# Padded rows in place of one fixed address residue for the split activations of an 18-stage network kernel

### Which function is being tuned?

```python
x = first_block(x, ...)    # 2 x [swiglu FFN, mixer of three attentions, swiglu FFN], norm
x = second_block(x, ...)   # FFN, conv, FFN, FFN, stick-breaking attention, FFN, norm
x = third_block(x, ...)    # NSA attention, PEER, FoX attention, PEER, norm
# FFN:   silu(x @ w_gate) * (x @ w_up) @ w_down          1024 -> 2816 -> 1024
# PEER:  h = gelu(u . x) for all 128*128 experts, gate * h summed with v
```

### What was edited?

`RESIDUE` and `LEAD` go. The chunks get a pitch larger than their content: `h_parts` and `early_parts` 2T + 16 words (2112 bytes, 64 more than before), `hidden_parts` 2T + 4 words (2064 bytes, 16 more). The two parts of a chunk stay 1024 bytes apart. The tensors start wherever the allocation comes to.

```diff
-HIDDEN_W = FC * 2 * T
-RESIDUE = 240
-LEAD = RESIDUE % 32 // 4
+H_ROW = 2 * T + 16
+HIDDEN_ROW = 2 * T + 4
+H_W = DC * H_ROW
+HIDDEN_W = FC * HIDDEN_ROW
+
+
+def by_chunks(flat, row):
+
+    return flat.rearrange("p (c r) -> p c r", r=row)[:, :, 0:2 * T].rearrange("p c (a t) -> p c a t", a=2)
...
-        at += (RESIDUE - 4 * LEAD - at) % 512
-        self.h = sbuf("h_parts", LEAD + DC * 2 * T, F32R)[:, LEAD:].rearrange("p (c a t) -> p c a t", a=2, t=T)
-        at = -(-at // 64) * 64
+        self.h = by_chunks(sbuf("h_parts", H_W, F32R), H_ROW)
         self.consts = sbuf("consts", CONST_W)
         self.vectors = sbuf("vectors", VEC_W)

-        room_end = end - (end - RESIDUE) % 512
-        self.room_words = (room_end - at) // 4
-        self.early = sbuf("early_parts", LEAD + DC * 2 * T, F32R, at + (RESIDUE - 4 * LEAD - at) % 512)[:, LEAD:].rearrange("p (c a t) -> p c a t", a=2, t=T)
+        self.room_words = (end - at) // 64 * 16
+        room_end = at + 4 * self.room_words
+        self.early = by_chunks(sbuf("early_parts", H_W, F32R, at), H_ROW)
         self.room = sbuf("room", self.room_words)
-        self.hidden = sbuf("hidden_parts", LEAD + HIDDEN_W, F32R, room_end - 4 * (LEAD + HIDDEN_W))[:, LEAD:].rearrange("p (c a t) -> p c a t", a=2, t=T)
+        self.hidden = by_chunks(sbuf("hidden_parts", HIDDEN_W, F32R, room_end - 4 * HIDDEN_W), HIDDEN_ROW)
...
-    assert k.taken <= k.room_words - DC * 2 * T
+    assert k.taken <= k.room_words - DC * HIDDEN_ROW
...
-    k.taken = DC * 2 * T + P
+    k.taken = H_W
...
-    k.taken = k.room_words - 4 * 2 * T
+    k.taken = k.room_words - 4 * HIDDEN_ROW
     v.seconds.append(k.carve(BATCH, NKEYS))
+    k.taken = k.room_words - 2 * HIDDEN_ROW
     v.staged = k.carve(2, BATCH, NKEYS // 2)
```

More of the change, by code:

```diff
@@ L585, in peer_views @@
     v.seconds = [k.carve(BATCH, NKEYS)]
-    assert k.taken <= k.room_words - 4 * 2 * T
+    assert k.taken <= k.room_words - 4 * HIDDEN_ROW
     k.taken = mark
     v.returned = k.carve(RETURNS, BATCH, NKEYS // 2)
-    k.taken = k.room_words - 4 * 2 * T
+    k.taken = k.room_words - 4 * HIDDEN_ROW
     v.seconds.append(k.carve(BATCH, NKEYS))
+    k.taken = k.room_words - 2 * HIDDEN_ROW
     v.staged = k.carve(2, BATCH, NKEYS // 2)
```

### Where does the old version spend its time?

One profiled execution on the slowest core, in us unless ns is written; L12 is line 12 of the kernel. 1 busy time (PEld: TensorE's weight loads), 2 busy tenths in 40 slices (PEclk: granted clock), 3 DMA queues, 4 the chain that ended last, 5 costly groups with the idle time before them and its releaser, 6 DMA issues.

```text
span 4194.8 us, 78481 instructions
## 1 busy us (share of the span) xinstructions
PE 3968.2 (95%) x34162; PEld 3841.2 (92%) x34162; DVE 2775.5 (66%) x4108; ACT 1881.4 (45%) x2336; POOL 172.7 (4%) x212
## 2 busy tenths in 40 slices
PE   7989999999998999989989999899999999899999
PEld 7978999899996999979987899899998899889998
DVE  5566665665655657556545799944856699974765
ACT  4445444454443545454435544344445544334443
POOL 0011000110000000010013100000000000000000
PEclk9999999899999999999988999999999999999999
DMA  5534555345454455534541354455754455345754
GB/s 207 194 113 142 194 188 196 112 151 191 170 193 144 171 191 191 181 107 156 192 175 41 132 197 162 145 190 191 261 191 152 140 176 197 137 164 195 250 202 151
DMA packets 118630, 716.57 MB, mean 171 GB/s; under 512 B 13952, under 2 KB 19728, under 8 KB 37008
## 3 DMA queue, kind: packets, MB, share of 16 engines
q1 hardware_dynamic: 90864, 660.64, 44.7%
q10 hardware_dynamic: 26400, 43.28, 3.0%
q0 software_dynamic: 1024, 7.64, 0.5%
HBM read 690.38 MB, written 21.13 MB: 170 GB/s over the span
## 4 chain that ended last, share of the span: by engine, by line
PE 75%; DVE 15%; ACT 5%; DMA 2%; issue 2%; ACTq 1%; DVEq 0%; SPq 0%
PE psum L649 23%; PE psum L650 22%; PE psum L651 22%; DVE slab_low L1873 5%; ACT slab_high L1394 3%; DVE room L2498 2%; DVE room L2495 1%; PE psum L1039 1%; DMA peer_gates<-room 1%; DVE room L2519 1%; DVE room L2513 1%; DVE h_parts L2156 1%; PE psum L1022 1%; PE psum L1052 1%; ACT room L1642 1%
## 5 line engine op out<-in xcount | busy, mean ns | idle before, releaser
L1873 DVE TENSOR_TENSOR slab_low<-slab,slab_high 128x2048 fp32r<-128x2048 f32 x622 | 1424.3, 2290 | 866.8 <-ACT slab_high L1394 864.4
L649 PE MATMUL psum<-h_parts,slab_high 128*128 128x256 f32 x5632 | 1584.1, 281 | 55.5 <-DVE h_parts L2156 45.0
L1394 ACT ACTIVATE slab_high<-slab 128x2048 fp32r<-128x2048 f32 x630 | 1191.3, 1891 | 914.1 <-PE psum L651 786.4
L650 PE MATMUL psum<-h_parts,slab_high 128*128 128x256 f32 x5632 | 1563.9, 278 | 0.0
L651 PE MATMUL psum<-h_parts,slab_low 128*128 128x256 f32 x5632 | 1563.8, 278 | 0.0
L649 PEld LDWEIGHTS psum<-h_parts,slab_high 128*128 128x128 f32 x5632 | 1071.2, 190 | 76.2 <-issue 48.5
L649 PE MATMUL psum<-hidden_parts,slab_high 128*128 128x256 f32 x3840 | 1068.2, 278 | 25.2 <-DVE hidden_parts L2527 9.7
L650 PEld LDWEIGHTS psum<-h_parts,slab_high 128*128 128x128 f32 x5632 | 1071.1, 190 | 2.6 <-issue 2.4
L651 PEld LDWEIGHTS psum<-h_parts,slab_low 128*128 128x128 f32 x5632 | 1070.3, 190 | 0.0
L650 PE MATMUL psum<-hidden_parts,slab_high 128*128 128x256 f32 x3840 | 1061.7, 276 | 0.0
L651 PE MATMUL psum<-hidden_parts,slab_low 128*128 128x256 f32 x3840 | 1061.5, 276 | 0.0
(11 more groups left out here) (322 smaller groups left out, 3292.8 us busy)
## 6 DMA issues: line engine op xcount, KB each, us to landing
slab<-in_up SPq DMA_DIRECT2D x176, 1024.0 KB, 4.8
slab<-in_keys_up SPq DMA_DIRECT2D x128, 1024.0 KB, 4.8
slab<-in_keys_down SPq DMA_DIRECT2D x128, 1024.0 KB, 4.8
slab<-in_down SPq DMA_DIRECT2D x88, 1024.0 KB, 4.8
slab<-in_w_in SPq DMA_DIRECT2D x16, 1024.0 KB, 4.8
slab<-in_wq SPq DMA_DIRECT2D x16, 1024.0 KB, 4.8
peer_gates<-room ACTq DMA_DIRECT2D x64, 256.0 KB, 2.1
room<-peer_gates ACTq DMA_DIRECT2D x64, 256.0 KB, 4.7
```

Source lines behind the costliest of these rows:

```text
L649: nc.tensor.matmul(out, lhs[0], rhs[0], start=first, stop=False, **options)
L650: nc.tensor.matmul(out, lhs[0], rhs[1], start=False, stop=False, **options)
L1394: nc.scalar.activation(k.high[m % PARTS][:, 0:width], k.slabs[m % RING][:, 0:width], ACT.Copy).then_inc(k.rounded.up())
L1873: nc.vector.tensor_tensor(k.low[m % RING][:, 0:width], k.slabs[m % RING][:, 0:width], k.high[m % PARTS][:, 0:width], ALU.subtract).then_in ...
```

### How long did it take before?

| | |
|---|---|
| median of three runs | 4190.26 us (4189.4 to 4196.19) |
| the profiled execution's own time | 4196.19 us |
| its span, first to last instruction | 4194.8 us |
| mean granted TensorE clock | 0.977 of 2.4 GHz |
| TensorE matmul busy / weight load busy | 95% / 92% of the span |
| VectorE / ScalarE busy | 66% / 45% |
| instructions | 78481, of them 34162 matmuls and 34162 weight loads |

### What happened to the run time?

The edit cost 2.6% of the run time.

The padded kernel takes 4300.02 us (median of 4 runs, 4296.73 to 4306.5) against 4190.62 us (4 runs): a ratio of 1.0261, 95% interval 1.0243 to 1.0279, slower by 109 us. The forecast was 4260, in a range of 4155 to 4335.

What follows compares the result with a forecast made beforehand. The prediction took the distance between successive three-part matmuls on TensorE as the bound. Slower matmuls +82 us, less 12 hidden, gave +70 on the profiled 4196.2, so 4266; that execution being 5.9 above the median, 4260 us, range 4155 to 4335.

Steps and rivals of the forecast that it cites:

- The bound, and where to look for it: Dense TensorE stretches: distance between three-part matmuls bounds the kernel, 113.3 ns; look at matmuls per 100 us, 884 before.
- The share of pairs that would be slow: Main matmuls on padded activations: half of the (chunk, tile) pairs slow, +2.9 ns on 28,000 matmuls, +82 us.
- The price of a slow pair: Main matmuls: a slow one takes 118.3 to 120.0 ns, at their midpoint 5.85 ns above 113.3.
- The two states: Main matmul stream: after a break up to about ten matmuls at 118.3 ns, then 113.3 until interrupted.
- What hides some of it: PEER stretches: some 4,000 slower matmuls eat into TensorE's 49.4 us wait for VectorE, hiding 12 us.
- The floor: Matmuls loading 128 columns: tile loads alone set 111.7 ns, so at most 1.6 ns, 45 us in all, to gain.
- "faster" rival: Main matmuls: moving differences shrink the 1.6 ns over 111.7 and the settling after breaks; about 4164 us, chance 0.21.
- Nothing for writers, constants and `room`: Activation writers keep their durations, and moved residues of constants and `room` cost nothing: 0 us each.
- The addresses: Padded activations: `hidden_parts` starts at residue 160, differences to the tiles 32 to 368; `h_parts` differences 0 to 448.
- No change: Main matmuls: pace may depend on how the streams fall in time, not on residues; 4190 us within 8, chance 0.20.
- Fully slower: Main matmuls: `h` never settles, most `hidden` chunks are bad; 5.5 ns on 28,000, +134 us, 4325 us, chance 0.15.
- half-slower case: Main matmuls: the likeliest case, half of the pairs slow; 4260 us, own range 4205 to 4300, chance 0.44.

Runs made afterwards that it cites:

- the parts done alone: Against the kernel before, h_parts and early_parts padded with hidden_parts unpadded: 4264.22 us, ratio 1.0172; only hidden_parts padded: 4232.36 us, ratio 1.0101.

### Why was the prediction right or wrong?

**The bound, and where to look for it: right.** The distance between main matmuls took all of the loss, at busy shares unchanged to within a point, and 847 matmuls in a dense stretch is between the 862 and the 840 that the prediction gave for half and for all.

**The share of pairs that would be slow: the term that was mis-sized.** "I choose half: half of the (chunk, tile) pairs fall in the good state", +2.9 ns. The measured term is 118.3 - 113.8 = +4.5 ns on 29,000 matmuls. In the padded kernel the fast chunks, `hidden_parts` at 112 and 192, have by the order of the code 528 of the 29,184 matmuls, 2% and not half; `h_parts` at 192, with three matmuls a chunk, has 118.7 ns and isn't fast. With 4.5 ns the same sum gives 28,000 x 4.5 = 126 where it had 82, and a time of 4304. Seeing one good and one bad difference in the earlier trace rows was no ground for half: the good one stood in the trace because it had been chosen, and says nothing of how many there are.

**The price of a slow pair: nearly right.** The two slow rows, 118.3 and 120.0, lie within the 117 to 120 ns that most differences cost. Their midpoint, 5.85 ns over the fast pace, was about 1 ns too high.

**The two states: half right.** The prediction said that the stream falls into the good state and stays, and took ten matmuls as the reason why jumps should hurt. At 112 it does fall in; at 64 and 192 the slow pace lasts as well as the fast one, which the trace of before, with one difference, could not show. That jumps hurt at all is shown only for the difference 192. With a fixed bad difference the loss is the same or larger (4304, 4316), so the term didn't depend on it.

**What hides some of it: right in kind, three times too large.** 12 us were to come off at the crossings, and TensorE's wait for VectorE was to fall by as much. It didn't fall (49.4 us before, 51.2 after). Yet the two stretches from the first crossing to the last, all engines (the third busy time is VectorE's), hardly grew; the kernel before:

```profile
2578.48:2727.88 149.40, 124.47 (x1066) 121.96 (x1067) 146.14 (x323) 43.77 (x54) 0.00 (x0) 1.00 0.39 136
3571.93:3722.39 150.46, 128.41 (x1066) 126.00 (x1067) 146.13 (x323) 44.43 (x54) 0.00 (x0) 0.97 0.39 136
```

and the padded kernel:

```profile
2640.71:2791.18 150.47, 126.31 (x1066) 123.76 (x1067) 146.29 (x323) 43.82 (x54) 0.00 (x0) 1.00 0.39 135
3661.00:3811.80 150.80, 126.26 (x1066) 123.72 (x1067) 146.21 (x323) 43.71 (x54) 0.00 (x0) 1.00 0.39 135
```

They took 1.4 us longer together, where their 2 x 552 main matmuls at 4.5 ns come to 5. VectorE is busy for 97 to 98% of them and sets the pace. So some 4 us were hidden, and not under 4,000 matmuls but under 1,100; in the second stretch part of that may be the half clock, which only the kernel before had there.

More came off elsewhere, and the sum has no term for it: 22 us less at half clock, of which 12 come back as matmuls at full clock, 8 us less of gaps and 7 us less of other matmuls. That is 131 + 12 - 22 - 8 - 7, within a microsecond of the 105 of the two traces. Why half-clock time fell from 195 to 170 us wasn't tested; in the ten other traces it lies between 177 and 218 us and doesn't follow the pace (218 with RESIDUE 496, which is as quick as before), so it can be a matter of the single execution.

**The floor: not shown.** The prediction took 111.7 ns for the pace of the tile loads alone. The 512 crossings of the code are plain float32 and stand in the trace as 1024 matmuls, so they are no main matmuls with half the columns, and no run shows what sets their pace. The "faster" rival, the lower end of the range and the 0 us for the constants and `room` rest on it. The 0 us came out (a record of a crossing took 278 ns after and 282 before); the gain didn't, as no kernel went below 113.3.

**Nothing for writers, constants and `room`: right.** The durations of L1848, L2532 and L2161 stayed within 2 ns of the earlier trace rows in the median, and the parts done alone leave nothing for the rest. That the constants and `room` cost nothing is supported by the kernel with all tensors moved by 64 bytes, too (4192.88).

**The addresses: one wrong.** `hidden_parts` starts at residue 96 and not at 160, since the usable end isn't where I took it to be. The differences run from 480 (-32) to 304 and not from 32 to 368. It changes the list of differences and no term; by luck both lists hold 112 and 192 once each, though the expected one also holds 368, which is 112 + 256.

**The rivals.** "No change" rested on the good state being a matter of time alone. It is one of time and of difference: every long stretch at 112 ends fast, none at 128 did. By the Trainium skill's "SBUF — State Buffer", section "Who interferes with whom", TensorE's two read ports are independent and TensorE never waits on anyone, so the result would have been 4190; the runs of this case disagree by 109 us, with only addresses changed. As to waits on other engines the traces agree: in dense stretches of the kernel before the distance stays at 113.3 ns while ScalarE and VectorE work on the same slabs. What costs here lies between TensorE's own two streams. "Fully slower" (4325) came nearer to 4300 than the forecast (4260), and what it says is what the runs showed: `h_parts` never settles and most of `hidden_parts` is bad, at 4.5 ns and not its 5.5. It had a chance of 0.15. The forecast had the way and the cause right, but its half was wrong: the time lies at the very edge of the half-slower case's own 4205 to 4300, and it was luck that the price per pair, too high, made up for a part of it. "Faster" had nothing: no difference goes below 113.3.

What the state is inside the engine stays open. The records of slow matmuls are longer (median 279 to 282 ns for 275) and those of their weight loads are not (188 for 188), but a matmul's end is modelled in these traces, so this doesn't show which of the two streams is held up; nor does any run show what they meet in every 256 bytes.

### What carries over to other kernels?

When a kernel is bound by back-to-back matmuls with a new tile each, count matmuls per 100 us at full clock instead of reading busy time, and look at the difference between the start addresses of the moving operand and the weight tile modulo 256. Here one fixed difference of 112 was worth 2.6% over a spread of differences, so keep pitches a multiple of 256 bytes and place the operands; padding rows gave each chunk a draw in which, with steps of 16 bytes, 14 of 16 differences lost. Which differences are good was measured for one shape alone (float32r, 128 weight columns, 256 moving columns, both contiguous) and has to be measured again for another. And a known good value in a trace is not a sample: before giving a change half of a loss, ask how the value at hand came to be there.

### What did the runs show of the hardware that was not expected?

- Main matmuls (float32r, 128 weight columns, 256 moving) at full clock ran at 113.3 ns or at 117 to 123 ns, by the difference of start addresses modulo 256 bytes; at half clock at 213 to 214 ns in all traces looked at, fast differences and slow.
- At differences of 64 and 192 both paces, 113.3 and 117.8 ns, are stable over more than 1400 matmuls in one execution. At 112 the slow pace gives way within 11 matmuls. With the one difference of 192 the time varied from run to run by 17 us.
- One word (4 bytes) off 112 costs 6 to 8 ns a matmul.
